# Experts' down projection as three fp32r products, with w_down split into two parts ahead of use

**Trace summary.** One profiled execution on the slowest core, in us unless ns is written; L12 is line 12 of the kernel. 1 busy time (PEld: TensorE's weight loads), 2 busy tenths in 40 slices (PEclk: granted clock), 3 DMA queues, 4 the chain that ended last, 5 costly groups with the idle time before them and its releaser, 6 DMA issues.

```text
span 1853.2 us, 28900 instructions
## 1 busy us (share of the span) xinstructions
PE 1788.0 (96%) x7675; PEld 1260.8 (68%) x7676; DVE 1035.9 (56%) x1847; ACT 710.1 (38%) x1240; POOL 271.8 (15%) x210
## 2 busy tenths in 40 slices
PE   6999998999999999899899999999999999999998
PEld 5788865687888645445567667677676676776675
DVE  5389668676322125555455667645465565576553
ACT  5212347514311112100344556444444454465442
POOL 0000000000000000000122232233322222222232
PEclk9999989999999999999999999999999999999999
DMA  4211111011141211510487889977777888789973
GB/s 156 91 46 46 40 29 41 7 52 35 51 153 51 105 73 57 204 40 23 173 279 264 288 280 370 357 251 249 237 270 269 272 286 290 253 299 357 350 255 48
DMA packets 99223, 324.21 MB, mean 175 GB/s; under 512 B 15392, under 2 KB 48288, under 8 KB 74208
## 3 DMA queue, kind: packets, MB, share of 16 engines
q1 hardware_dynamic: 68816, 241.89, 34.3%
q0 software_dynamic: 28048, 73.20, 16.7%
q10 hardware_dynamic: 2304, 8.39, 1.1%
HBM read 299.02 MB, written 56.89 MB: 192 GB/s over the span
## 4 chain that ended last, share of the span: by engine, by line
PE 87%; DMA 6%; DVE 3%; ACT 2%; issue 1%; SPq 0%; ACTq 0%; DVEq 0%
PE ps L404 24%; PE ps L421 15%; PE ps L930 14%; PE ps L959 6%; DMA main<-w_up 5%; PE ps L843 5%; PE ps L874 5%; PE ps L391 4%; PE ps L948 3%; PE ps L856 2%; PE ps L383 2%; PE ps L1015 1%; PE ps L411 1%; PE ps L361 1%; ACT probs L529 1%
## 5 line engine op out<-in xcount | busy, mean ns | idle before, releaser
L421 PE MATMUL ps<-main,rest 128*128 x736 | 331.2, 593 | 0.0
L449 DVE TENSOR_TENSOR w_lo<-main,w_hi (+1 forms) x256 | 296.7, 1219 | 26.2 <-ACT w_hi L443 26.1
L404 PE MATMUL ps<-w_hi,x_hi 128*128 (+1 forms) x752 | 301.5, 401 | 4.5 <-DVE x_lo L675 3.5
L404 PE MATMUL ps<-w_hi,x_lo 128*128 (+1 forms) x752 | 294.4, 392 | 0.0
L404 PE MATMUL ps<-w_lo,x_hi 128*128 (+1 forms) x752 | 293.7, 391 | 0.0
L443 ACT ACTIVATE w_hi<-main (+1 forms) x256 | 257.0, 1061 | 37.4 <-SPq L294 36.5
L421 PEld LDWEIGHTS ps<-main,rest 128*128 128x128 f32 x736 | 132.7, 190 | 132.2 <-issue 132.2
L684 DVE SCALAR_TENSOR_TENSOR rest<-rest,ps 128x256 f32<-128x256 f32 x93 | 61.9, 666 | 193.4 <-ACT rest L568 192.7
L675 DVE TENSOR_TENSOR x_lo<-ps,x_hi 128x512 fp32r<-128x512 f32 x188 | 121.1, 686 | 82.0 <-ACT x_hi L544 82.0
L404 PEld LDWEIGHTS ps<-w_hi,x_hi 128*128 128x128 f32 x752 | 141.7, 188 | 33.1 <-issue 6.6
L404 PEld LDWEIGHTS ps<-w_hi,x_lo 128*128 128x128 f32 x752 | 141.3, 188 | 30.1
(11 more groups left out here) (238 smaller groups left out, 2510.9 us busy)
## 6 DMA issues: line engine op xcount, KB each, us to landing
main<-w_gate SPq DMA_DIRECT2D x64, 1024.0 KB, 6.9
main<-w_up SPq DMA_DIRECT2D x64, 1024.0 KB, 9.7
main<-w_down SPq DMA_DIRECT2D x64, 1024.0 KB, 11.7
g_raw<-w_in SPq DMA_DIRECT2D x16, 512.0 KB, 3.8
x_first<-x SPq DMA_DIRECT2D x8, 512.0 KB, 8.0
ag_raw<-w_in SPq DMA_DIRECT2D x8, 512.0 KB, 7.0
wo_sb<-w_o SPq DMA_DIRECT2D x1, 4096.0 KB, 15.4
main<-x SPq DMA_DIRECT2D x8, 512.0 KB, 3.3
```

The lines of the kernel that those rows point to most:

```text
L404: mm = pe.matmul(ps[2 + par][:, :], xp[:, cols], gu_cols(wp, e, k), start=(k == 0 and i == 0), stop=(k == KD - 1 and i == 2))
L421: mm = pe.matmul(ps[4 + n][:, :], hsT2[par][:, P * k:P * k + P], dn_cols(e, k, n), start=(k == 0), stop=(k == KF - 1))
L449: dve.tensor_tensor(w_lo[:, bass.ds((e % 2) * GU + j * PIECE, PIECE)], raw_gu[:, bass.ds((e % NGU) * GU + j * PIECE, PIECE)], w_hi[:, bass ...
```

**Starting point.**

| what | value |
| --- | --- |
| time, median of 3 runs | 1856.21 us (1855.33 to 1858.37) |
| the profiled execution | 1855.08 us |
| its span | 1853.2 us |
| PE busy | 1788.0 us (96%) |
| DVE busy | 1035.9 us (56%) |
| ACT busy | 710.1 us (38%) |
| POOL busy | 271.8 us (15%) |
| chain that ended last | PE 87%, DMA 6%, DVE 3%, ACT 2% |
| L421, down projection | 736 instructions, 331.2 us, 593 ns each |
| L449, w_lo on DVE | 256 instructions, 296.7 us, 1219 ns each |
| L443, w_hi on ACT | 256 instructions, 257.0 us, 1061 ns each |
| L684, weighing on DVE | 93 instructions, 61.9 us, 666 ns each |

**Task.**

```python
def expert_block(args):
    tok, w, e = args
    xb = h_pad[tok]
    y = (jax.nn.silu(xb @ w_gate[e]) * (xb @ w_up[e])) @ w_down[e]
    return y * w[:, None].astype(y.dtype)
...
yb = lax.map(expert_block, (slot_tok.reshape(n_blocks, DISPATCH_BLOCK),
                            slot_w.reshape(n_blocks, DISPATCH_BLOCK), block_expert))
routed = jax.ops.segment_sum(yb.reshape(n_slots, d), slot_tok, num_segments=n + 1)[:n]
```

**Patch.** The down projection becomes three fp32r products, like gate and up: ScalarE writes the high parts of w_down and of the turned hidden rows, VectorE the low parts, w_down in two pieces of 1024 columns two blocks ahead. ScalarE evicts both halves of the output. The hidden rows move to buffers of their own, some small tables move to other columns, the semaphores y_evA and y_evD become one, and the first two blocks' w_down is split ahead of the loop. VectorE takes the pieces of w_lo in two pairs, with the low half of the hidden rows between them.

```diff
--- before.py
+++ after.py
@@ -162,14 +164,19 @@
         slot_key = bias_t[:, 0:512]
         row_w = bias_t[:, 512:512 + NT * EXP]
         rb_row = bias_t[:, 1152:1216]
-        blk_i = bias_t[:, 1216:1352].bitcast(I32)
-        end_i = bias_t[:, 1352:1416].bitcast(I32)
+        blk_i = bias_t[:, 3464:3600].bitcast(I32)
+        end_i = bias_t[:, 3600:3664].bitcast(I32)
         nb_i = bias_t[:, 1416:1480].bitcast(I32)
-        idx_g = bias_t[:, 1480:1488].bitcast(I32)
-        idx_s = bias_t[:, 1488:1496].bitcast(I32)
+        idx_g = bias_t[:, 3664:3672].bitcast(I32)
+        idx_s = bias_t[:, 3672:3680].bitcast(I32)
         idx_all = bias_t[:, 3328:3328 + MAXBLK + 8].bitcast(I32)
         hs2 = [bias_t[:, 1536 + F * i:1536 + F * (i + 1)] for i in range(2)]
         hsT2 = [bias_t[:, 2048 + F * i:2048 + F * (i + 1)] for i in range(2)]
+        hs_b = [bias_t[:, 3072:3072 + F], gate_row[:, 0:F]]
+        hsT_hi = parts("hsT_hi", 36992, 2 * F)
+        hsT_lo = nc.alloc_sbuf_tensor_at("hsT_lo", [P, 2 * F], F32R, offset=gate_at + 4 * F)[:, :]
+        dn_lo = parts("dn_lo", NGU * GU, NDN * DN)
+        dn_hi = parts("dn_hi", 32768, 2 * DN)
         silu2 = [bias_t[:, 2560 + F * i:2560 + F * (i + 1)] for i in range(2)]
         rt = bias_t[:, 3072:3328]
 
...
@@ -406,26 +413,28 @@
 
         def turn_h(pe, b, par):
             pe.wait_ge(s["hs_ready"], b + 2)
-            pe.wait_ge(s["hsT_ev"], b + 1)
+            pe.wait_ge(s["hsT_lo_ready"], b + 1)
             for k in range(KF):
-                mm = pe.transpose(ps[7][:, P * k:P * k + P], hs2[par][:, P * k:P * k + P], ident)
+                mm = pe.transpose(ps[7][:, P * k:P * k + P], hs_b[par][:, P * k:P * k + P], ident)
             mm.then_inc(s["hsT_done"], 1)
 
         def down(pe, b, par, e):
-            pe.wait_ge(s["dn_here"], e + 1)
-            pe.wait_ge(s["hsT_ev"], b + 2)
-            pe.wait_ge(s["y_evA"], b + 1)
-            pe.wait_ge(s["y_evD"], b + 1)
+            pe.wait_ge(s["dn_lo_ready"], DN_PIECES * e + DN_PIECES)
+            pe.wait_ge(s["hsT_lo_ready"], b + 2)
+            pe.wait_ge(s["y_ev"], 2 * b + 2)
             for n in range(2):
                 for k in range(KF):
-                    mm = pe.matmul(ps[4 + n][:, :], hsT2[par][:, P * k:P * k + P], dn_cols(e, k, n), start=(k == 0), stop=(k == KF - 1))
+                    cols = slice(F * par + P * k, F * par + P * k + P)
+                    hi, lo = dn_cols(dn_hi, 2, e, k, n), dn_cols(dn_lo, NDN, e, k, n)
+                    for i, (hp, wp) in enumerate(((hsT_hi, hi), (hsT_hi, lo), (hsT_lo, hi))):
+                        mm = pe.matmul(ps[4 + n][:, :], hp[:, cols], wp, start=(k == 0 and i == 0), stop=(k == KF - 1 and i == 2))
             mm.then_inc(s["y_done"], 1)
 
         def gu_cols(w, e, k):
             return w[:, bass.ds((e % 2) * GU + k * F, KD * F + F)].rearrange("p (a f) -> p a f", f=F)[:, ::KD, :]
 
-        def dn_cols(e, k, n):
-            return raw_dn[:, bass.ds((e % NDN) * DN + (k * D + 512 * n), 512)]
+        def dn_cols(w, ring, e, k, n):
+            return w[:, bass.ds((e % ring) * DN + (k * D + 512 * n), 512)]
 
         def first_block(eng, b, e, e_before, split, pieces):
 
...
@@ -449,6 +458,19 @@
                 dve.tensor_tensor(w_lo[:, bass.ds((e % 2) * GU + j * PIECE, PIECE)], raw_gu[:, bass.ds((e % NGU) * GU + j * PIECE, PIECE)],
                                   w_hi[:, bass.ds((e % 2) * GU + j * PIECE, PIECE)], ALU.subtract).then_inc(s["w_lo_ready"], 1)
 
+        def dn_split_hi(act, b, e, pieces):
+
+            act.wait_ge(s["dn_here"], e + 1)
+            for j in pieces:
+                act.activation(dn_hi[:, bass.ds((e % 2) * DN + j * DN_PIECE, DN_PIECE)], raw_dn[:, bass.ds((e % NDN) * DN + j * DN_PIECE, DN_PIECE)],
+                               ACT.Copy).then_inc(s["dn_hi_ready"], 1)
+
+        def dn_split_lo(dve, b, e, pieces):
+            for j in pieces:
+                dve.wait_ge(s["dn_hi_ready"], DN_PIECES * e + (1 + j))
+                dve.tensor_tensor(dn_lo[:, bass.ds((e % NDN) * DN + j * DN_PIECE, DN_PIECE)], raw_dn[:, bass.ds((e % NDN) * DN + j * DN_PIECE, DN_PIECE)],
+                                  dn_hi[:, bass.ds((e % 2) * DN + j * DN_PIECE, DN_PIECE)], ALU.subtract).then_inc(s["dn_lo_ready"], 1)
+
         def rms_act(act, count, t, src):
 
             act.activation(hr[t % 2], src, ACT.Square, accum_out=st[:, t:t + 1]).then_inc(s["ssq_ready"], 1)
...
@@ -545,7 +567,9 @@
 
         def copy_hT(act, b, par):
             act.wait_ge(s["hsT_done"], b + 2)
-            act.activation(hsT2[par], ps[7][:, 0:F], ACT.Copy).then_inc(s["hsT_ev"], 1)
+            if not (isinstance(b, int) and b < 2):
+                act.wait_ge(s["y_done"], b - 1)
+            act.activation(hsT_hi[:, F * par:F * par + F], ps[7][:, 0:F], ACT.Copy).then_inc(s["hsT_hi_ready"], 1)
 
         def store_acc(act, j):
 
...
@@ -675,13 +699,18 @@
                 dve.tensor_tensor(x_lo[:, D * par + 512 * j:D * par + 512 * j + 512], ps[j][:, :],
                                   x_hi[:, D * par + 512 * j:D * par + 512 * j + 512], ALU.subtract).then_inc(s["xT_lo"], 1)
 
+        def copy_hT_lo(dve, b, par):
+
+            dve.wait_ge(s["hsT_hi_ready"], b + 1)
+            dve.tensor_tensor(hsT_lo[:, F * par:F * par + F], ps[7][:, 0:F], hsT_hi[:, F * par:F * par + F], ALU.subtract).then_inc(s["hsT_lo_ready"], 1)
+
         def weigh(dve, b, u, e):
 
             par = u % 2
             dve.wait_ge(s["silu_ready"], b + 1)
             if not (isinstance(b, int) and b == 0):
                 dve.wait_ge(s["hsT_done"], b)
-            dve.scalar_tensor_tensor(out=hs2[par].rearrange("p (k q) -> p q k", k=KF), in0=silu2[par].rearrange("p (q k) -> p q k", k=KF),
+            dve.scalar_tensor_tensor(out=hs_b[par].rearrange("p (k q) -> p q k", k=KF), in0=silu2[par].rearrange("p (q k) -> p q k", k=KF),
                                      scalar=rows_in[u][:, bass.ds(D + e, 1)], in1=ps[2 + par][:, F:2 * F].rearrange("p (q k) -> p q k", k=KF),
                                      op0=ALU.mult, op1=ALU.mult).then_inc(s["hs_ready"], 1)
 
...
@@ -798,14 +827,13 @@
 
                 gather(pool, b + 4, u, last_token)
 
-                copied, before = pool.to_reg(b + 2), pool.to_reg(16 * b)
+                copied, before = pool.to_reg(2 * b + 4), pool.to_reg(16 * b)
                 pool.wait_ge(s["acc_first"], 16 * NT // 2)
                 pool.wait_ge(s["acc_out"], 16 * NT // 2)
                 pool.wait_ge(s["to_ready"], returns)
                 if not (isinstance(b, int) and b == 0):
                     pool.wait_ge(s["y_out"], before)
-                pool.wait_ge(s["y_evA"], copied)
-                pool.wait_ge(s["y_evD"], copied)
+                pool.wait_ge(s["y_ev"], copied)
                 pool.indirect_dma_start(out, bass.IndirectOffsetOnAxis(ap=named, axis=0),
                                         y_sb[u % 2], None, bounds_check=last_token, oob_is_err=False, compute_op=ALU.add
                                         ).then_inc(s["y_out"], 16)
...
@@ -1202,28 +1230,32 @@
             store_acc(act, NT - 1)
             act.wait_ge(s["tab_ready"], 3)
             nblk = act.value_load(end_i[0:1, EXP - 1:EXP], min_val=0, max_val=MAXBLK)
-            act.sem_inc(s["hsT_ev"], 1)
-            act.sem_inc(s["y_evA"], 1)
+            act.sem_inc(s["y_ev"], 2)
             copy_xT_act(act, 0, 0)
             act.wait_ge(s["acc_out"], 16 * NT // 2)
             e1 = expert_of(act, 1)
             first_block(act, 1, e1, 0, split_hi, range(PIECES))
             copy_xT_act(act, 1, 1)
             silu_act(act, 0, 0)
+            act.wait_ge(s["tok_w_out"], 16)
+            first_block(act, 0, 0, None, dn_split_hi, range(DN_PIECES))
             copy_hT(act, 0, 0)
+            first_block(act, 1, e1, 0, dn_split_hi, range(DN_PIECES))
             first_block(act, 2, expert_of(act, 2), e1, split_hi, range(PIECES))
 
             def body(b, u):
                 silu_act(act, b + 1, (u + 1) % 2)
-                e, e_before = expert_of(act, b + 3), expert_of(act, b + 2)
+                e, e_before, e_last = expert_of(act, b + 3), expert_of(act, b + 2), expert_of(act, b + 1)
                 copy_xT_act(act, b + 2, u % 2)
                 first_block(act, b + 3, e, e_before, split_hi, (0, 1))
                 act.wait_ge(s["y_done"], b + 1)
                 if not (isinstance(b, int) and b < 2):
                     act.wait_ge(s["y_out"], 16 * b - 16)
-                act.activation(y_sb[u % 2][:, 0:512], ps[4][:, :], ACT.Copy).then_inc(s["y_evA"], 1)
+                for n in range(2):
+                    act.activation(y_sb[u % 2][:, 512 * n:512 * n + 512], ps[4 + n][:, :], ACT.Copy).then_inc(s["y_ev"], 1)
                 copy_hT(act, b + 1, (u + 1) % 2)
                 first_block(act, b + 3, e, e_before, split_hi, (2, 3))
+                first_block(act, b + 2, e_before, e_last, dn_split_hi, range(DN_PIECES))
 
```

(19 more changed lines are left out.)

**Predicted.** The prediction took TensorE, never resting in the expert loop, as the bound: 65 us saved over 92 blocks, less 22 us (14 full DMA, 4 VectorE's lag, 4 splits and last eviction), gives 43 us and 1813 us, range 1802 to 1830.

**After the run.** The edit cost 1.6% of the run time.

| | time | against the kernel before |
| --- | --- | --- |
| before | 1855.77 us, median of 4 | 1 |
| changed | 1885.31 us (1882.03 to 1889.68), median of 4 | 1.0157, interval 1.014 to 1.0174 |

The change makes the kernel 1.6% slower, about 30 us. These are lines of the page of the changed kernel: busy times, the chain that ended last by engine and by line, and groups of instructions.

The account below looks back on a forecast made before the run.

Parts of the forecast that it names:

- A shorter down projection lies on the path: Expert loop: TensorE is busy 50.00 of 50.00 us in most windows, so a block falls from 10.0 to 9.3 us.
- Twelve fp32r products take 2.73 us instead of 3.44: Down projection on TensorE: twelve fp32r matmuls at 0.228 us replace four fp32 ones, 0.70 us less per block, 65 over 92.
- ScalarE has about 9.2 us of work in a block that opens an expert: ScalarE, six weight pieces and its evictions: about 9.2 us against a 9.3 us block; engines catch up in other blocks.
- VectorE's lag costs 4 us: VectorE in blocks that open an expert: at most 9.9 us of work, estimated 9.6, costing perhaps 4 us in all.
- The stretches in which the DMA engines are full cannot shrink, 14 us off: Some 200 us of the loop with DMA shares of 1.00 and 1.01 can hardly shrink by 7%: 14 us taken off.
- The two splits ahead of the loop and the last eviction, 4 us: Before the loop and at its end: two w_down splits and both output halves evicted on one engine cost 4 us.
- The strongest way to the other side: ScalarE's and VectorE's queues pace 64 expert-opening blocks at 10.6 us, not 9.3: 83 us, ending at 1875; slower had 0.04.

**Why the prediction was wrong.**

The forecast was 1813 us, 43 us faster; the kernel took 1885.31 us, 30 us slower.

**The main cause** is a third read of the block table into a register of ScalarE, which the change adds between silu and x_hi of every block. With that read left out in three steps of four, and all else of the change kept, the kernel took 1841.29 us, 44 us less. With all three reads moved behind the x_hi copies, and the same instructions otherwise, it took 1844.47 us, 41 us less. Put into the kernel before by itself, the read cost 13 us (1868.84 us), although ScalarE was busy for only 38% of the span there. Silu is ScalarE's first work on a block's gate product, and x_hi its copies of the high part of the rows that TensorE needs next.

The change needs the expert of block b + 1 to tell whether a w_down must be split. The value is read in the same line as the two that the kernel read already. A read is 0.28 us, and with the register work around it each holds up what follows by about 0.6 us (1253.42 to 1254.04 us below); one of the three is often longer, as in this piece of the changed kernel's chain (start us, us, what; ACTq is ScalarE's sequencer):

```profile
1253.42 0.28 ACTq L326
...
1254.04 0.27 ACTq L326
...
1254.65 1.16 ACTq L326
...
1256.16 0.09 ACT x_hi L566
```

The profile counts none of it as busy. It shows as idle time of ScalarE before x_hi that issue ended: 16.7 us in 7 places before, 133.5 us in 64 places after. From silu to x_hi it is 2.4 us on average in such a block. Other such waits the profile puts down to TensorE's transposes, though these had ended earlier: over all blocks silu to x_hi took 1.41 us in the median before and 2.02 us after, and 0.87 us with the reads moved. In the piece above x_hi and VectorE's low part x_lo take another 2.2 us until TensorE can begin its next gate and up products.

The reads also became slower. 61 of the changed kernel's 278 took over 0.4 us, against 34 of 186 before; with the third read left out in three steps of four it was 12 of 209, and with the reads moved 21 of 278. So the 41 and 44 us hold the wait for the added read and that for stretched reads together.

The Trainium skill, page "Perfetto Trace Analysis", section "Sequencer Loop", says that engine instructions are pushed into a queue while the sequencer itself executes control instructions. The trace agrees: the first read starts 0.09 us after silu starts, while silu is still running, and x_hi starts only behind the last read. The same page, section "Identifying the Most-Contended Engine", finds the bottleneck by occupancy for ScalarE and VectorE; here ScalarE has 46% and still sets the pace of most blocks, by time that counts as no occupancy.

Point by point:

- *A shorter down projection lies on the path, since TensorE never rests.* It held for the kernel before, but the step that failed is the one behind it: that shortening TensorE's work shortens the block. The forecast put the next path in line, over the register reads, at nothing. Before, the way from gate and up over silu, two reads, x_hi and x_lo back to TensorE had a few tenths of a microsecond of room: x_lo ended at 1411.95 us and the first product that needs it started at 1412.65. The change took 0.70 us of TensorE's cover away and put 0.6 us and more into the way; put into the kernel before, whose cover was whole, the same read cost 13 us and not 44. No block of the changed kernel took under 9.7 us. With the splitting of w_down left out, 29 blocks had three reads and no splitting at all; their median was 10.3 us and none took under 9.6.
- *Twelve fp32r products take 2.73 us instead of 3.44.* Right: 2.75 us in the chain. Where the third read was left out, 37 of 91 blocks took up to 9.5 us, most of them 9.32 or 9.40; the steps that kept all three reads took 9.79 us or more.
- *ScalarE has about 9.2 us of work in a block that opens an expert.* The term was mis-sized, since it summed only instructions that count as busy. One such block of the changed kernel took 10.67 us from silu to silu, and ScalarE was idle in it only in front of x_hi, for 2.33 us that are the reads. The counted work was 8.3 us and would have fitted into 9.3: where two reads stood there instead of three, 11 of the 35 blocks with all six pieces took up to 9.5 us.
- *VectorE's lag costs 4 us.* Too small, though not the cause: leaving out all splitting of w_down, on both engines, gave 12 us (1873.08 us), and 13 us on top of the moved reads. The forecast let the engines catch up in blocks that open no expert; but the pieces of w_down come one block behind those of gate and up, and 90 of 91 blocks had some splitting, 35 of them all six pieces. With the second half of the output evicted by VectorE again the kernel took 1871.35 us, 14 us less; the stretched reads fell from 61 to 14 there, so it does not tell which of the two engines was the fuller one.
- *The stretches in which the DMA engines are full cannot shrink, 14 us off.* Right in kind and somewhat too small. In the kernel with the third read left out in three steps of four, the seven blocks from 1657.37 us took 78.1 us, where the kernel before had taken 75.9 us for the same seven, and the ten from 1125.70 us took 106.6 us against 100.3. A gain of 0.7 us a block would have been 4.9 and 7.0 us there; instead 2.2 and 6.3 us were lost, together 20 us off. What lengthened these blocks was not isolated.
- *The two splits ahead of the loop and the last eviction, 4 us.* Not seen: the first silu of the loop started at 909.29 us where it had started at 909.71, and from the last silu to the end it was 17.2 us where it had been 17.6.
- *The strongest way to the other side: the queues of ScalarE and VectorE pace the blocks that open an expert at 10.6 us, ending at 1875 us.* Close in size: 36 of 91 blocks took over 10.5 us. But the queues' work alone did not fill them: with the splits left out 32 still did, with the reads moved 13.

What stays open: why some reads are long. Of the changed kernel's 61 reads of over 0.4 us, 40 lay across the issue of a weights' load by SyncE or started at most 1.2 us behind one, but 21 did not, and 81 reads as near to an issue were short. So the issue alone does not explain it, and no run changed its time. Also open is what paces the kernel without any of this, 1831.18 us with the reads moved and the splits left out, 18 us above the forecast; its chain names the indirect DMAs that add rows to out (DMA 34% of the span).

**What to carry to other kernels.**

Before shortening the engine that is busy all the time, time the loop that goes around it through the other engines, from its last product over evictions and copies to its next one, and compare the room in it with what is to be saved. Register reads and their arithmetic belong to that sum though no busy time shows them: look for idle time ended by issue, check whether the releaser that the profile names had ended long before, and put such reads behind the operation that the next engine waits for, or keep the value in a register. Here this turns a change that loses 1.6% into one that gains 0.8%.

**What the runs showed of the hardware.**

A read of one word of SBUF into a register (TENSOR_LOAD) took 284 ns in the median on ScalarE and 1552 ns at most:

```profile
L326 ACTq TENSOR_LOAD <-rest x278: 272/284/1552, 906.5 to 1867.5; - x139
```

The Trainium skill, page "DMA: Bandwidth & Descriptors", section "Latency and other measured facts", states a floor of about 600 ns for tensor_load. The trace does not agree for this kind of read, with 272 ns at the least; with the register work beside it, one read keeps the sequencer for about 0.6 us, and three of them with one long for 2.6 us. How many reads took over 0.4 us changed with the program around them, from 14 to 61 of the same 278. A short wait of this kind can also cascade. This is ScalarE in the changed kernel, where two of three reads were long:

```profile
1041.21 0.38 ACT L592 ACTIVATE rest<-ps 128x256 f32<-128x256 f32 x1
1044.72 1.09 ACT L566 ACTIVATE x_hi<-ps 128x512 fp32r<-128x512 f32 x2 [3.13 <-issue]
...
1054.27 0.38 ACT L592 ACTIVATE rest<-ps 128x256 f32<-128x256 f32 x1 [1.54 <-PE ps L411]
```

x_hi started 3.51 us after silu, the high parts of the weights fell behind with it, and the next block's silu came 13.06 us later. Three blocks of the changed kernel took 13 us; with the splits or the third read left out none of these three took over 11.1 us.
